# Gate and up products of a SwiGLU block as seven half-K products for two by two blocks, on eight cores

## What was changed

Gate and up of a slab are taken as a product of two by two blocks. The contraction of 1024 is cut into two halves (four matmuls each), the 256 hidden columns into two blocks of 128, and a pair of tiles makes the two blocks of tokens. Seven products of half the contraction, four matmuls for gate and four for up and each pair, replace the eight. Four of the seven weight blocks and five of the h blocks that they use are sums or differences, made in bf16 by VectorE: those of the weights for each slab (`ws`) and those of h once for each pair and block (`ds`). Some products are accumulated in a PSUM bank that holds an earlier one; ScalarE copies others to SBUF, VectorE adds those to the bank, ScalarE takes SiLU there, and VectorE multiplies gate by up (`hm`).

In group 0 this holds for slabs 2 to 10 of either SwiGLU block, in group 1 for slabs 0 to 10 of the first and 2 to 10 of the second. Group 1 has four tiles of 258 columns (C, D, E, F; pairs C with D and E with F) in place of three. The ring has 3 slots of 7168 columns in place of 6 of 4096, and down and mixer weights come in larger slabs. The buffers of the mixer and of the seven products share one tensor, `tmp`; E and F are loaded into it early, and again into their place after A is stored. Ones-matmuls come later in the order, and the last norm of B is spread over the first slabs of group 1.

The core of the diff:

```diff
-WIDTHS = (512, 512, 512, 264, 256)
-XBLOCKS = (512, 256, 256, 512, 264, 256)
-XW = (520, 512, 512)
+WIDTHS = (512, 512, 258, 258, 258, 258)
+XBLOCKS = (512, 256, 256, 258, 258, 258, 258)
+XW = (516, 512, 516)
...
-NSLOT = 6
-SLOT = 4096
+NSLOT = 3
+SLOT = 7168
...
+C = Tile("C", 258, 1024, 0, 0, 0, 2, 0, 1024)
+Dt = Tile("D", 258, 1282, 258, 1, 0, 2, 258, 1282)
+E = Tile("E", 258, 1540, 516, 0, 258, 0, 0, 1540)
+F = Tile("F", 258, 1798, 774, 1, 258, 0, 258, 1798)
+PAIRS = (((A, B),), ((C, Dt), (E, F)))
+def lanes(g):
+    return [(pair, q) for q in range(2) for pair in PAIRS[g]]
+PHASE = {"a": (2, 4), "b1": (6, 1), "b2": (0, 0), "c1": (4, 2), "c2": (5, 5), "c3": (1, 6), "c4": (3, 3)}
+WSUM = ((4, 2, 3, ALU.add), (5, 1, 4, ALU.subtract), (6, 0, 5, ALU.add), (3, 1, 3, ALU.subtract))
+HSUM = ((4, 0, 2), (0, 0, 1), (5, 2, 1), (6, 3, 2), (3, 1, 3))
+WSUM_OF = {4: 0, 5: 1, 6: 2, 3: 3}
+HSUM_OF = {4: 0, 0: 1, 5: 2, 6: 3, 3: 4}
+BLOCK = {"21": (1, 0), "11": (0, 0), "12": (0, 1), "22": (1, 1)}
...
-                if pend is not None and o == 0:
+                if pend is not None and o == 2:
                     out.append(("ss", pend, n))
-                if pend is not None and o == 2:
-                    out.append(("na", pend, n))
+                if pend is not None and o == 3:
...
+    def seven(k, first, g, extra):
+        for s in range(first, 11):
+            nxt = s + 1 if s < 10 else None
+            def part(*more):
+                st.extend(more)
+                if extra:
+                    st.extend(extra.pop(0))
+            def ws(i):
+                return [("ws", k, nxt, g, i)] if nxt is not None else []
+            if s == first:
+                part(("sp", k, s, g, "a"))
+                part(("sp", k, s, g, "b1"))
+            part(("sp", k, s, g, "c1"), *ws(0))
+            part(("sp", k, s, g, "b2"), ("sg", k, s, g, "21"))
+            part(("sp", k, s, g, "c2"), ("hm", k, s, g, "21"), *ws(1), *ws(2))
+            if nxt is not None:
+                part(("sp", k, nxt, g, "a"))
+            st.append(("sg", k, s, g, "11"))
+            part(("sp", k, s, g, "c3"), ("hm", k, s, g, "11"), *ws(3))
+            if nxt is not None:
+                part(("sp", k, nxt, g, "b1"))
+            st.append(("sg", k, s, g, "12"))
+            part(("sp", k, s, g, "c4"), ("hm", k, s, g, "12"), ("hm", k, s, g, "22"))
...
+    pend = down(1, [A, B], 1, [])
+    follow(pend, 1, w_in([A, B]), 2)
...
-    extra = [[("i0", C, c, 0)] for c in range(7)]
-    extra += [[("i0", C, 7, 0), ("fa", C, 0)], [("ss", C, 0)], [("na", C, 0)]]
-    pend = down(2, [A, B], 3, extra, None)
-    g1 = gateup(1, [C, Dt, E], 5)
-    st += [g1[0], ("ss", pend, 3), g1[1], ("na", pend, 3), g1[2], g1[3]]
-    st += [("i0", Dt, c, 0) for c in range(8)] + [("fa", Dt, 0)]
-    st += [g1[4], ("ss", Dt, 0), g1[5], ("na", Dt, 0)]
-    st += [("i0", E, c, 0) for c in range(8)] + [("fa", E, 0)]
-    st += [g1[6], ("ss", E, 0), g1[7], ("na", E, 0)]
-    st += g1[8:]
-    pend = down(1, [C, Dt, E], 1, [], None)
-    follow(pend, 1, w_in([C, Dt, E]))
-    steps, pend = w_out([C, Dt, E], 2)
+    follow(pend, 2, ordinary(2, [(0, A), (1, A)]), 1)
+    w, h = ws(2, 2, 0), ds(0, 0, 2)
+    b = ordinary(2, [(0, B), (1, B)])
+    st += h[:1] + b[:1] + w[:2] + b[1:2] + w[2:3] + h[1:2] + b[2:3] + h[2:4] + b[3:] + w[3:] + h[4:]
+    seven(2, 2, 0, [])
+    i0 = {t: [("i0", t, c, 0) for c in range(8)] + [("fa", t, 0)] for t in (C, Dt, E, F)}
+    na = {t: [("ss", t, 0), ("na", t, 0, 0, 8)] for t in (C, Dt, E, F)}
+    extra = [[], i0[C], [], i0[Dt], na[C], i0[E], na[Dt], i0[F], na[E], na[F][:1] + ds(1, 0, 0), na[F][1:],
+             ds(1, 1, 0), ws(1, 0, 1)]
+    pend = down(2, [A, B], 3, extra)
+    extra = [[], [("ss", pend, 3)]] + [[("na", pend, 3, c, c + 1)] for c in range(8)]
+    seven(1, 0, 1, extra)
...
+                    if len(ln) == 2:
+                        bank = {"a": l, "b": 2 + l, "c": 4 + 2 * (sl % 2) + l}[ph[0]]
+                    else:
+                        bank = {"a": l, "b": l, "c": 4 + l}[ph[0]]
+                    by = "act" if ph[0] in "ab" or (ph == "c4" and q == 0) else "dve"
+                    product(("sp", k, sl, g, ph, l), by, bank, ("gu", k, sl, g))
...
+                    elif kind == "sp":
+                        _, k, s, g, ph = st
+                        slot = slab_slot["gu", k, s, g]
+                        wq, hq = PHASE[ph]
+                        npair = len(PAIRS[g])
+                        for l, (pair, q) in enumerate(lanes(g)):
+                            key = ("sp", k, s, g, ph, l)
+                            W = pair[0].W
+                            wait_bank(key)
+                            wait_summand(k, s, g, ph, pair, l % npair)
+                            for kc in range(4):
+                                o = wq * 1024 + kc * 256 + q * 128
+                                m = pe.matmul(banks[P.bank[key]][:, 0:W], lhsT=ring[:, slot, o:o + 128],
+                                              rhs=hb[:, hq, kc, pair[0].hcol:pair[0].hcol + W],
+                                              start=ph in ("a", "b1", "c1") and kc == 0, stop=kc == 3, skip_group_check=True)
+                            m.then_inc(mm_done, 1)
...
+                    elif kind == "sp" and st[4] in ("a", "b1", "b2"):
+                        _, k, s, g, ph = st
+                        npair = len(PAIRS[g])
+                        at = {"a": SA, "b1": SB1 + 1032 * (s % 2), "b2": SB2}[ph]
+                        back, old = {"a": (1, "21"), "b1": (2, "12"), "b2": (1, "11")}[ph]
+                        for l, (pair, q) in enumerate(lanes(g)):
+                            key = ("sp", k, s, g, ph, l)
+                            if (k, s - back, g, old, l % npair) in P.hm:
+                                on.wait_ge(hid_done, P.hm[k, s - back, g, old, l % npair])
+                            on.wait_ge(mm_done, P.no[key])
+                            act.copy(out=lane_buf(at, g, l), in_=banks[P.bank[key]][:, 0:pair[0].W]).then_inc(act_evac, 1)
...
+                    elif kind == "sg":
+                        _, k, s, g, q = st
+                        at = {"21": SA, "11": SB2, "12": SB1 + 1032 * (s % 2)}[q]
+                        ph = {"21": "c1", "11": "c2", "12": "c3"}[q]
+                        for p in range(len(PAIRS[g])):
+                            on.wait_ge(dve_evac, P.evac["sp", k, s, g, ph, p])
+                            act.activation(out=lane_buf(at, g, p), in_=lane_buf(at, g, p),
+                                           func=AF.Silu).then_inc(silu_done, 1)
...
+                        out, in0, in1, op = WSUM[i]
+                        if i in (1, 2):
+                            on.wait_ge(wsum_done, P.wsum[k, s, g, i - 1])
+                        dve.tensor_tensor(out=weights(slot, out), in0=weights(slot, in0), in1=weights(slot, in1),
+                                          op=op).then_inc(wsum_done, 1)
...
+                        dve.tensor_tensor(out=h_rows(out, first), in0=h_rows(in0, first), in1=h_rows(in1, first),
+                                          op=ALU.subtract).then_inc(hsum_done, 1)
...
+                    elif kind == "sp" and st[4] in ("c1", "c2", "c3"):
+                        _, k, s, g, ph = st
+                        at, old = {"c1": (SA, "a"), "c2": (SB2, "b2"), "c3": (SB1 + 1032 * (s % 2), "b1")}[ph]
+                        for l, (pair, q) in enumerate(lanes(g)):
+                            key = ("sp", k, s, g, ph, l)
+                            on.wait_ge(act_evac, P.evac["sp", k, s, g, old, l])
+                            on.wait_ge(mm_done, P.no[key])
+                            dve.tensor_tensor(out=lane_buf(at, g, l), in0=lane_buf(at, g, l),
+                                              in1=banks[P.bank[key]][:, 0:pair[0].W], op=ALU.add).then_inc(dve_evac, 1)
...
+                            if q == "22":
+                                key = ("sp", k, s, g, "c4", npair + p)
+                                on.wait_ge(act_evac, P.evac["sp", k, s, g, "c4", p])
+                                on.wait_ge(mm_done, P.no[key])
+                                dve.tensor_tensor(out=out, in0=gate_buf(s, g, p), in1=banks[P.bank[key]][:, 0:pair[0].W],
+                                                  op=ALU.mult).then_inc(dve_evac, 1)
+                            else:
+                                at = {"21": SA, "11": SB2, "12": SB1 + 1032 * (s % 2)}[q]
+                                ph = {"21": "c1", "11": "c2", "12": "c3"}[q]
+                                on.wait_ge(silu_done, P.silu_t[k, s, g, q, p])
+                                on.wait_ge(dve_evac, P.evac["sp", k, s, g, ph, npair + p])
+                                dve.tensor_tensor(out=out, in0=lane_buf(at, g, p), in1=lane_buf(at, g, npair + p),
+                                                  op=ALU.mult).then_inc(hid_done, 1)
...
+                load_x(Dt)
```

(125 more changed lines are left out.)

280 lines of the change are left out of this document (186 added, 94 removed).

## What the kernel has to compute

```python
def swiglu(h, w_gate, w_up, w_down):
    return (jax.nn.silu(h @ w_gate) * (h @ w_up)) @ w_down

def reference(x, ...):
    x = x + 0.5 * swiglu(rms_norm(x, norm_ffn1), ffn1_w_gate, ffn1_w_up, ffn1_w_down)
    h = rms_norm(x, norm_mix)
    v, b, c, u = split(h @ w_in)                 # 512 columns each
    y_a = b * causal_depthwise_conv(c * v, conv_w)
    y_b = pool_scale * groupwise_linear(trailing_mean(u) - u, pool_w)
    x = x + concat(y_a, y_b) @ w_out
    x = x + 0.5 * swiglu(rms_norm(x, norm_ffn2), ffn2_w_gate, ffn2_w_up, ffn2_w_down)
    return rms_norm(x, norm_final)
```

## Where the time went without the edit

| | before |
|---|---|
| median of 3 runs (lowest to highest) | 1184.3 us (1182.6 to 1189.14) |
| profiled execution, time | 1184.12 us |
| profiled execution, span of the slowest core | 1182.8 us |
| TensorE matmul busy (PE) | 1115.3 us, 94% |
| TensorE weight load busy (PEld) | 625.6 us, 53% |
| VectorE busy (DVE) | 415.1 us, 35% |
| ScalarE busy (ACT) | 311.7 us, 26% |
| DMA packets of the ring's queue (q0) | 39.1% of 16 engines' span |

### Its profile

The page is one execution under the profiler, slowest core; times in us unless marked ns, Lnnn a source line. Parts: engine busy times, 40 slices in busy tenths (PEclk is TensorE's granted clock), DMA queues, the critical chain, the costliest instruction groups (busy, mean ns, idle before and its releaser), DMA issues.

```text
span 1182.8 us, 17418 instructions; the slowest of 8 cores (1170.4 to 1182.8 us)
## 1 busy us (share of the span) xinstructions
PE 1115.3 (94%) x6284; PEld 625.6 (53%) x6368; DVE 415.1 (35%) x802; ACT 311.7 (26%) x645; POOL 51.5 (4%) x101
## 2 busy tenths in 40 slices
PE   6899999997999999999949999999989799999997
PEld 2544444443444444444416766576456566666665
DVE  3312121247773212124433222124676632222215
ACT  4311111133443111122332211112354431111112
POOL 1100000000000000000000000000000000000000
PEclk9999999998999999999978999999999899999999
DMA  8973222560752652225860652232608317322123
GB/s 180 178 142 66 49 50 38 98 116 1 128 104 47 115 131 50 49 40 105 137 220 1 118 111 50 50 61 53 116 1 146 74 32 143 61 50 50 25 50 144
DMA packets 25059, 99.94 MB, mean 84 GB/s; under 512 B 2832, under 2 KB 9104, under 8 KB 18832
## 3 DMA queue, kind: packets, MB, share of 16 engines
q0 software_dynamic: 13968, 81.93, 39.1%
q1 hardware_dynamic: 10320, 16.36, 4.2%
q10 hardware_dynamic: 688, 0.54, 0.1%
HBM read 172.32 MB, written 8.42 MB: 153 GB/s over the span
## 4 chain that ended last, share of the span: by engine, by line
PE 83%; DVE 7%; DMA 5%; issue 3%; ACT 1%; DVEq 0%; POOL 0%; SPq 0%; ACTq 0%; POOLq 0%
PE ps L547 49%; PE ps L598 24%; PE ps L638 5%; PE ps L661 4%; DVE hb L809 2%; DMA outT<-xs 2%; DMA xs<-xT 2%; PE ps L625 1%; DMA ring<-wst 1%; DVE lvl L855 1%; DVE xs L819 1%; ACT sq L679 1%; DVE t1b L888 1%; DVE xs L839 1%; DVE hid L860 0%
## 5 line engine op out<-in xcount | busy, mean ns | idle before, releaser
L547 PE MATMUL ps<-hb,ring 128*128 128x512 bf16 (+2 forms) x3537 | 618.8, 336 | 3.3 <-DVE hid L827 0.6
L547 PEld LDWEIGHTS ps<-hb,ring 128*128 128x128 bf16 x3584 | 351.2, 98 | 268.8 <-issue 12.2
L598 PE MATMUL ps<-hid,ring 128*128 128x512 bf16 (+2 forms) x1738 | 306.3, 337 | 1.3
L827 DVE TENSOR_TENSOR hid<-silu,ps 128x512 bf16<-128x512 f32 (+2 forms) x224 | 128.5, 575 | 456.9 <-PE ps L547 427.5
L598 PEld LDWEIGHTS ps<-hid,ring 128*128 128x128 bf16 x1760 | 172.1, 98 | 133.9
L709 ACT ACTIVATE silu<-ps 128x512 f32<-128x512 f32 (+2 forms) x224 | 113.1, 507 | 449.9 <-PE ps L547 445.0
L679 ACT ACTIVATE sq<-xs 128x512 bf16<-128x512 f32 (+2 forms) x168 | 85.0, 526 | 321.9 <-DVE xs L833 253.2
L833 DVE SCALAR_TENSOR_TENSOR xs<-ps,xs 128x512 f32<-128x512 f32 (+2 forms) x80 | 46.9, 586 | 201.9 <-PE ps L598 201.9
L910 POOL DMA_DIRECT2D ring<-wst x96 | 50.8, 533 | 1078.8 <-PE ps L547 605.9
L638 PE MATMUL ps<-hb,ring 128*128 128x512 bf16 (+2 forms) x475 | 88.8, 343 | 0.3
L809 DVE SCALAR_TENSOR_TENSOR hb<-xs,gains_sb,rstd 128x512 bf16<-128x512 f32 (+2 forms) x128 | 69.2, 615 | 15.5 <-ACT rstd L686 15.5
(11 more groups left out here) (47 smaller groups left out, 242.8 us busy)
## 6 DMA issues: line engine op xcount, KB each, us to landing
ring<-wst POOLq DMA_DIRECT2D x48, 1024.0 KB, 11.4
ring<-wst POOLq DMA_DIRECT2D x32, 704.0 KB, 5.9
ring<-wst POOLq DMA_DIRECT2D x8, 768.0 KB, 9.2
outT<-xs SPq DMA_DIRECT2D x12, 512.0 KB, 8.3
xs<-xT SPq DMA_DIRECT2D x8, 512.0 KB, 9.7
xs<-xT SPq DMA_DIRECT2D x12, 256.0 KB, 6.6
ring<-wst POOLq DMA_DIRECT2D x8, 256.0 KB, 11.2
xs<-xT SPq DMA_DIRECT2D x4, 264.0 KB, 4.7
```

The lines of the kernel that those rows point to most:

```text
L547: m = pe.matmul(banks[P.bank[key]][:, 0:t.W], lhsT=ring[:, slot, o:o + 128], rhs=h_ap(t, kc), start=kc == 0, stop=kc == 7)
L598: m = pe.matmul(banks[P.bank[key]][:, 0:t.W], lhsT=ring[:, slot, fc * 128:fc * 128 + 128], rhs=hid_ap(t, fc), start=fc == 0, stop=fc == FC ...
L827: dve.tensor_tensor(out=hid_ap(t, 2 * s + f), in0=silu[:, P.silu["gu", k, s, t, f], 0:t.W], in1=banks[P.bank[key]][:, 0:t.W], op=ALU.mult) ...
```

## Timing with the edit

The kernel now needs 5.8% less time.

The changed kernel takes 1116.93 us, the median of 4 runs (lowest 1115.35), against 1183.78 us before: a ratio of 0.9423 [0.9382, 0.9463] (in brackets the 95% interval). It is faster, and the forecast was 1118 us with a range of 1088 to 1158. On a second chip it took 1117.48 us beside 1184.53 us, 0.9421 [0.936, 0.9482]. On the chip of three of the experiments (no sums, early load alone, two parts) and of the first run of eight products one die ran at a lower clock throughout, so their spans are medians of the other die's cores; in this measure the kernel before has 1179.0 us on both chips of the experiments, and the changed kernel, which was not run on that chip, 1113.3 us on the second one. From one execution of a kernel to the next this span moves by 2 to 4 us.

A forecast was written before the change was run, and what follows sets the result against it. TensorE was taken to bound the kernel where the change acts. From 1184 us, less 65 for the products, plus 22 for full VectorE, norm of B and crowded mixer, less 23 for shrunk waits, came 1118 us, range 1088 to 1158.

The forecast's parts named there:

- The products: Gate and up, 18 slabs of the first group, 20 of the second: an eighth less TensorE time each, about 65 us saved.
- A full VectorE: Second group's seven-product slabs: VectorE at 11.9 us beside 12.3 us of TensorE, costing 0.6 us in 20 slabs, 12 us.
- The norm of B in the first slabs: First of the second group's slabs: the final norm of B falls into a full VectorE and costs 5 us.
- The crowded mixer: Mixer: four 258-column tiles crowd it and cost 5 us.
- The shrunk waits: Store of A holding up D and E (24.19 us in chain) and ones-matmuls (28.9 us): about 23 us given back.

## Looking back

### Why the prediction was right, and where its parts were not

The main cause of the gain is the eighth of the gate and up matmuls that is no longer done. The changed kernel took 1117.48 us, and with eight products put back and all else left as changed 1174.75 us: 57.3 us of the 67 us between before and after. The other 9.8 us are the rest of the change, in balance.

**The products, forecast as 65 us: right.** It was read as an eighth of the time of a slab in stretches in which TensorE is always busy, times 38 slabs, less a little for missing records. The distance of two loads of the ring, which is the time of a slab, fell from 13.81 to 12.09 us and from 14.00 to 12.33 us, and 18 x 1.72 + 20 x 1.67 = 64.4 us. That is an exact eighth in group 0 (56 matmuls of 512 columns at 0.2159 us, as 64 before). In group 1 it is a little less, because the same columns are cut into more matmuls: eight products on the 258-column tiles took 14.09 us a slab, not 14.00. The Trainium skill, "TensorE: Matmul & The Clock Gate", section "Back-to-back issue gap", gives an isolated matmul of N columns at full clock N / 2.4 + 2.5 ns, which is 215.8 ns for 512 columns and 110.0 ns for 258, and a stream of matmuls of 512 columns about 131 ns each. Here, in a stream, 12.09 / 56 = 215.9 ns and 12.33 / 112 = 110.1 ns agree with the formula, and the figure for a stream does not hold.

**A full VectorE that costs 0.6 us in each slab of group 1, forecast as 12 us: wrong.** This step summed the mean durations of 24 operations, with twice 417 ns as a bound for a weight sum, got 11.9 us beside 12.3 us of TensorE, and concluded that late handovers would reach TensorE. Two things made it too large. A weight sum took 687 ns, not 834 ns. And operations overlap: in 117 us, 9.5 slabs, VectorE was busy for 95.2 us, 10.0 us a slab, which leaves 2.3 us. With the weight and h sums left out, its share fell from 81% to 62% and the matmuls kept their rate (9.10 a microsecond against 9.09). This fits the order of the steps, in which a bank is needed again only after a later product has run; that order was not tried alone.

**The norm of B in the first slabs, forecast as 5 us: there is a loss, but the norm alone does not make it.** The eleven slabs of that stretch take 138.9 us, 3.3 us more than 11 x 12.33 us, and TensorE's two waits there, 0.76 and 1.25 us, lie in the first two slabs. The norm of B stands there too when the sums are left out, and the stretch then takes 136.9 us without these waits; with eight products it takes 155.3 us, 0.3 us more than 11 x 14.09 us. So 2.0 of the 3.3 us go with the sums.

**The crowded mixer, forecast as 5 us: the size about right.** The input projection of group 1 grew by 7.0 us. Loading its slabs in two parts took away 2.9 us of it, a wait for the ring that the prediction did not have, and 4.1 us stayed, whose cause is open: of these TensorE was busy longer for about half and idle longer for about half.

**The shrunk waits, forecast as 23 us: right in size, too simple in cause.** With eight products on the new tiling, gate and up of the first block of group 1 took 155.3 us against 173.3 us before, and the output projection of group 1 32.6 against 37.6 us: together 23.0 us. Only part of it is the store of A. With the early load of D and E put alone into the kernel before, the span fell by 10.5 us: the wait of 12.64 us fell to 0.99 us, but the next one, 3.30 us before, was then 4.07 us. So a piece of 24.19 us in the chain of waits was worth less than half its length once it was gone, since the tile after it had a limit of its own: VectorE had to write the norm of D before it could add up the squares of E.

**What the prediction did not have.** The sums of h and of the first weights stand on VectorE in the second down product of group 0, where it already norms four tiles; the sum of squares of A comes late behind sums of h (3.12 us), TensorE waits 2.57 us, and with the granted clock then at 0.57 for 4 us the next 65 matmuls take 16.09 us in place of 14.41 us. The stage grew by 4.6 us, and without the sums by 0.2 us. Gate and up of the second block and the end of group 1 grew by 4 to 5 us each against what the products alone would give; with eight products they grew as well (158.9 against 154.1 us, 91.6 against 86.9 us), so this belongs to the four tiles and the new order, and no run took them apart. The traces show where it lies. In gate and up of that block TensorE waits 1.70 us, 14 us after its start, for a product of gate and up that VectorE makes behind the norm of the last tile (3.26 us); it does so with eight products too, and the kernel before has no such wait. The end has no more matmul time (79.5 us from its first to its last matmul, 79.7 to 80.0 us before): after the last matmul 11.8 us pass in place of 6.9 us, while the last stores, of 258 columns in place of 256, land in 5.7 to 9.4 us in place of 2.4 to 2.5 us. The prediction had no term for the stores. These losses (4.6, 4.8 and 4.7 us) come by chance to about the 12 us that the full VectorE was to cost, which is why the sum was 1 us from the median while one of its terms was wrong.

### What to carry to other kernels

Where TensorE was busy for all of a stretch, half-K products with seven in place of eight gave back their full eighth in the steady slabs, with the sums, copies and additions on VectorE and ScalarE beside it; VectorE could be busy for 81% with TensorE busy for 116.97 of 117 us. Take a sum of mean durations as an upper bound of what an engine is busy for, and look for the price at the seams, where the sums for the next stretch meet other work in the same queue. When a long transfer stands in the chain of waits, ask what the next limit behind it is before its length goes into the sum. And where tiles change their width, look at the last stores too, which land after the last matmul.

### What the runs showed of the hardware

A VectorE addition of two bf16 tensors of 1024 columns takes 687 ns, as long as one of 512 columns in f32 with an operand in PSUM, and 240 additions of 422 ns kept the engine busy for 96.6 us and not 101.3 us. One wait of TensorE of 2.57 us was followed by 4 us at a granted clock of 0.57, in which it was busy for 3.94 us. The last stores of 258.0 KB took 5.7 to 9.4 us to land in the changed kernel, and 7.6 to 11.5 us without the sums on another chip; those of 256.0 KB took 2.4 to 2.5 us in the kernel before, and 2.5 us with the early load alone on that other chip.
